# Three weight blocks in step at the entry of a stage, two of them split ahead into spare slots by GpSimd

### What is the reference?

```
# first block
h = h + rms_norm(mix, g_mix_post)            # mix = [...] @ w_out       (out1)
m = rms_norm(h, g_mlp_pre) @ w_up            # entry of stage mlp1
m = square(relu(m)) @ w_down
h = h + rms_norm(m, g_mlp_post)
gate = sigmoid(h @ w_ple_gate)               # entry of stage gate
h = h + gate * rms_norm(p @ w_ple_proj, g_ple)
# second block
hn = modulate(rmsnorm(h, norm_mix_g), shift, scale)
proj = hn @ w_in                             # entry of stage in2
...
x = x + g_m * (y @ w_out)                    # (out2)
hn = modulate(rmsnorm(x, norm_ffn_g), shift, scale)
u = hn @ w_up                                # entry of stage mlp2
```

### What was edited?

`next_two` becomes `next_three`: each new half tile goes through three blocks, the second and third each one tile behind the one before. Blocks 0 and 1 of the stage are split by GpSimd in the stage ahead into spare slots of the big memory (`split_spare`), and block 2 into its ring slot when that is free; block 3 is split once 12 of the 16 half tiles of x_lo are written. ScalarE splits no weights at the entries any more. In the gate stage, where the spare slots are four of those of the embedding, its tiles are loaded in four pieces, the last two after the second block is used. What in2 and mlp2 do is of the same form as what is shown for mlp1 and gate.

```diff
-    def split_low(pool, b):
+    def split_one(pool, b, used):
         slot = b % 2
+        pool.wait_ge(w_landed[slot], 16 * (b // 2 + 1))
+        pool.wait_ge(w_used, used)
+        nc.gpsimd.tensor_tensor(w_hi[:, slot, :], w_raw[:, slot, :], one.to_broadcast([P, S]),
+                                ALU.mult).then_inc(w_split, 1)
         pool.wait_ge(w_split, b * 2 + 1)
         nc.gpsimd.tensor_tensor(w_lo[:, slot, :], w_raw[:, slot, :],
                                 w_hi[:, slot, :].bitcast(F32), ALU.subtract).then_inc(w_split, 1)
-    def split_high(act, b):
-        ...
+    def split_spare(pool, b, spare):
+        raw = w_raw[:, b % 2, :].rearrange("q (a n) -> q a n", a=2)
+        high, low = spare
+        pool.wait_ge(w_landed[b % 2], 16 * (b // 2 + 1))
+        pool.wait_ge(w_split, b * 2)
+        nc.gpsimd.tensor_tensor(high, raw, one.unsqueeze(2).to_broadcast([P, 2, HALF]), ALU.mult).then_inc(w_split, 1)
+        pool.wait_ge(w_split, b * 2 + 1)
+        nc.gpsimd.tensor_tensor(low, raw, high.bitcast(F32), ALU.subtract).then_inc(w_split, 1)
...
-    def next_two(pe, g0, x_hi, x_lo, at_step, lag=2):
+    def next_three(pe, g0, spares, x_hi, x_lo, at_step, third=None):
         for c in range(2):
+            for i in range(10):
+                for u in range(3):
+                    k = i - u
+                    if not 0 <= k < 8:
+                        continue
+                    if c == 0 and k == 0:
+                        pe.wait_ge(w_split, (g0 + u) * 2 + 2)
+                        pe.wait_ge(*pair_free.at(min(u, 1) - 1))
+                        if u == 2 and third is not None:
+                            third()
+                    if u == 0:
+                        pe.wait_ge(*tile_lo.at(8 * c + k + 1))
+                    last = half_step(pe, ring_part(g0 + 2, k) if u == 2 else spare_part(spares[u], k),
+                                     x_hi, x_lo, k, 2 * u + c, c)
+                    if c == 1 and k == 7:
                         last.then_inc(w_used, 1)
                 if c == 0 and i in at_step:
                     at_step[i]()
...
     def out1_pool(pool):
         split_blocks(pool, GO + 2, GM)
-        split_low(pool, GM)
+        pool.wait_ge(*half_full.at(2))
+        for u in range(2):
+            split_spare(pool, GM + u, mlp1_spares[u])
...
     def mlp1_pool(pool):
-        split_low(pool, GM + 1)
-        split_blocks(pool, GM + 2, GM + 64)
+        split_one(pool, GM + 2, GM + 1)
+        pool.wait_ge(*tile_lo.at(12))
+        split_one(pool, GM + 3, GM + 2)
+        split_blocks(pool, GM + 4, GM + 64)
+        for u in range(2):
+            split_spare(pool, GG + u, gate_spares[u])
...
     def mlp1_scalar(act):
-        split_high(act, GM)
         residual_high(act, 0, 0, gain)
...
     def mlp1_tensor(pe):
-        next_two(pe, GM, x_hi, x_lo, {2: stat_1})
-        use_block(pe, GM + 2, GM % 2, 8, 1, x_hi, x_lo, 0, 2, 2, 4)
+        next_three(pe, GM, mlp1_spares, x_hi, x_lo, {2: stat_1})
         pe.wait_ge(*rstd_ready.at(4))
         pe.wait_ge(*square_added.at(8))
         half_stat(pe, 0)
...
     def gate_sync(sp):
...
-        for h in range(2):
-            sp.dma_start(emb[:, 4 * h:4 * h + 4, :], ...)
-        load_blocks(sp, GG + 4, GI + 3)
+        load_emb(0, loaded)
+        load_emb(2, loaded)
+        load_blocks(sp, GG + 4, GG + 5)
+        sp.wait_ge(w_used, GG + 4)
+        load_emb(4, emb_in)
+        load_emb(6, emb_in)
+        load_blocks(sp, GG + 5, GI + 3)
...
     def gate_tensor(pe):
-        next_two(pe, GG, x_hi, x_lo, {1: lambda: stat(13), 2: lambda: stat(14), 4: lambda: stat(15)})
-        dense(pe, GG + 2, 4, 8, 1, x_hi, x_lo, job0=2)
+        next_three(pe, GG, gate_spares, x_hi, x_lo, {1: lambda: stat(13), 2: lambda: stat(14), 4: lambda: stat(15)},
+                   lambda: pe.wait_ge(*rstd_ready.at(1)))
+        use_block(pe, GG + 3, (GG + 3) % 2, 8, 1, x_hi, x_lo, 0, 3, 1, 2)
+        dense(pe, GG + 4, 2, 8, 1, x_hi, x_lo, job0=4)
```

More of the change, by code:

```diff
@@ L234, in _program @@
     emb_stored = [F(f"emb_stored_{n}") for n in range(4)]
+    emb_in = F("emb_in")
     q_hi, q_landed = F("q_hi"), F("q_landed")
@@ L335, in split_low, with whole_spares @@
                                 w_hi[:, slot, :].bitcast(F32), ALU.subtract).then_inc(w_split, 1)
-    def split_high(act, b):
[L338 to L342, removed]
+    def split_spare(pool, b, spare):
[6 more added lines that the diff above has]
+        nc.gpsimd.tensor_tensor(low, raw, high.bitcast(F32), ALU.subtract).then_inc(w_split, 1)
+    def whole_spares(name, first):
+        t = [slots(f"{name}_{n}", first + n, 1, F32R, [P, 2, HALF])[:, :, :] for n in range(4)]
+        return (t[0], t[1]), (t[2], t[3])
     def product(pe, slot, at, nk, x_hi, x_lo, k0, banks, ks=None):
@@ L398, in half, with half_step, ring_part, spare_part @@
         return slice(c * HALF, (c + 1) * HALF)
-    def half_step(pe, slot, x_hi, x_lo, k, bank, c):
-        for n, (w, x) in enumerate(((w_hi, x_hi), (w_hi, x_lo), (w_lo, x_hi))):
-            last = nc.tensor.matmul(ps[:, bank, :], w[:, slot, k * P:(k + 1) * P], x[:, k, half(c)],
+    def half_step(pe, w_parts, x_hi, x_lo, k, bank, c):
+        high, low = w_parts
+        for n, (w, x) in enumerate(((high, x_hi), (high, x_lo), (low, x_hi))):
+            last = nc.tensor.matmul(ps[:, bank, :], w, x[:, k, half(c)],
                                     start=k == 0 and n == 0, stop=k == 7 and n == 2)
         return last
+    def ring_part(b, k):
+        return [w[:, b % 2, k * P:(k + 1) * P] for w in (w_hi, w_lo)]
+    def spare_part(spare, k):
+        return [w[:, k // 4, k % 4 * P:(k % 4 + 1) * P] for w in spare]
     def last_two(pe, g0, x_hi, x_lo, job, between, at):
@@ L416, in last_two @@
                         between()
-                    last = half_step(pe, (g0 + u) % 2, x_hi, x_lo, k, 2 * u + c, c)
+                    last = half_step(pe, ring_part(g0 + u, k), x_hi, x_lo, k, 2 * u + c, c)
                 last.then_inc(half_full.sem if c == 0 else w_used, 1)
-    def next_two(pe, g0, x_hi, x_lo, at_step, lag=2):
+    def next_three(pe, g0, spares, x_hi, x_lo, at_step, third=None):
         for c in range(2):
[L423 to L437, removed]
+            for i in range(10):
[13 more added lines that the diff above has]
+                    if c == 1 and k == 7:
                         last.then_inc(w_used, 1)
@@ L1317, in _program @@
     h_f = slots("hidden", 36, 4)
+    mlp1_spare = slots("mlp1_spare", 24, 8, F32R)
+    mlp1_spares = [tuple(mlp1_spare[:, 4 * u + 2 * n:4 * u + 2 * n + 2, half(0)] for n in range(2)) for u in range(2)]
+    gate_spare = [[slots(f"gate_spare_{u}_{n}", at_slot, 1, F32R, [P, 2, HALF])[:, :, :] for n, at_slot in enumerate(pair_at)]
+                  for u, pair_at in enumerate(((32, 36), (33, 37)))]
+    gate_spares = [tuple(t) for t in gate_spare]
     ada_raw = temp("ada_raw", 3, 2)
@@ L1457, in mlp1_scalar @@
             residual_high(act, k, 0, gain)
-            if k == 1:
-                split_high(act, GM + 1)
             if k == 3:
@@ L1647, in _program, with entry_pair @@
     sq_res = slots("residual_square", 24, 2)
+    EMB_AT = (2, 3, 6, 7, 0, 1, 4, 5)
+    in2_spares = whole_spares("in2_spare", 26)
+    def entry_pair(n):
+        return 2 if n == 2 else n % 2
     def gate_sync(sp):
@@ L1652, in gate_sync, with load_emb @@
         sp.dma_start(emb_rstd[:, 0, :], emb_dram[8, :, :]).then_inc(loaded.sem, 16)
-        for h in range(2):
-            sp.dma_start(emb[:, 4 * h:4 * h + 4, :], emb_dram[4 * h:4 * h + 4, :, :].rearrange("m p n -> p m n")
-                         ).then_inc(loaded.sem, 16)
-        load_blocks(sp, GG + 4, GI + 3)
+        def load_emb(k, flag):
+            sp.dma_start(emb[:, EMB_AT[k]:EMB_AT[k] + 2, :], emb_dram[k:k + 2, :, :].rearrange("m p n -> p m n")
+                         ).then_inc(flag.sem, 16)
+        load_emb(0, loaded)
[5 more added lines that the diff above has]
+        load_blocks(sp, GG + 5, GI + 3)
         sp.wait_ge(*dve_step.at(8))
@@ L1660, in gate_pool @@
     def gate_pool(pool):
[L1661 to L1664, removed]
+        split_one(pool, GG + 2, GG + 1)
+        pool.wait_ge(*tile_lo.at(12))
+        split_one(pool, GG + 3, GG + 2)
+        split_blocks(pool, GG + 4, GI)
+        pool.wait_ge(*residual_ready.at(16))
+        for u in range(2):
+            split_spare(pool, GI + u, in2_spares[u])
     def gate_square(act, k, c=None):
@@ L1680, in gate_scalar @@
         square(11)
-        split_high(act, GG)
         for k in range(8):
@@ L1685, in gate_scalar @@
                 square(12 + k)
-            if k == 3:
-                split_high(act, GG + 1)
             if k == 6:
@@ L1695, in gate_scalar @@
             act.wait_ge(*evac.at(k - 1))
-            nc.scalar.activation(gate[:, k % 2, :], pair(k % 2), ACT.Sigmoid).then_inc(pair_free.sem, 1)
```

(42 more changed lines are left out.)

### Where does the old version spend its time?

How to read it: one execution, slowest core, us unless ns; L and a number is a source line. 1 busy time by engine, 2 the same in 40 slices (tenths; PEclk the granted TensorE clock), 3 DMA queues, 4 the chain that set the end, 5 groups by cost and what they waited for, 6 DMA issues and landing times.

```text
span 3076.9 us, 34139 instructions
## 1 busy us (share of the span) xinstructions
PE 2952.5 (96%) x13230; PEld 2345.1 (76%) x13230; DVE 1580.1 (51%) x1566; ACT 795.4 (26%) x1062; POOL 1042.4 (34%) x466
## 2 busy tenths in 40 slices
PE   6999998899999999899999999999998999999998
PEld 5876676688888888677888866766886888888886
DVE  3629954734555555873332165555545333343356
ACT  2128953311212221331002133234013111111112
POOL 2330023344444444234444430410442344444342
PEclk9999999999999999899999989999999999999999
DMA  2121032112222222221313343421321111111112
GB/s 109 48 76 24 5 123 76 42 69 96 95 95 95 95 97 73 90 97 49 116 69 123 111 95 124 107 49 45 148 88 41 48 48 48 48 48 48 48 48 75
DMA packets 84976, 232.99 MB, mean 76 GB/s; under 512 B 19280, under 2 KB 27728, under 8 KB 84112
## 3 DMA queue, kind: packets, MB, share of 16 engines
q1 hardware_dynamic: 79584, 211.49, 20.9%
q10 hardware_dynamic: 5296, 20.19, 1.6%
HBM read 176.26 MB, written 28.05 MB: 66 GB/s over the span
## 4 chain that ended last, share of the span: by engine, by line
PE 72%; issue 12%; DVE 5%; POOL 2%; ACT 1%; DMA 0%; SPq 0%; POOLq 0%; DVEq 0%; ACTq 0%
PE ps L350 57%; PE ps L1219 3%; PE ps L2319 2%; PE ps L2292 2%; PE ps L1996 1%; PE ps L2333 1%; DVE stick_sp L971 1%; PE ps L2709 1%; POOL w_lo L318 1%; PE ps L403 1%; POOL w_hi L315 1%; DVE stick_sp_hi L982 1%; DVE stick_a L995 1%; PE ps L3197 1%; PE ps L1551 0%
## 5 line engine op out<-in xcount | busy, mean ns | idle before, releaser
L315 POOL TENSOR_TENSOR w_hi<-w_raw,inv_count 128x1024 fp32r<-128x1024 f32 x194 | 372.1, 1918 | 1653.5 <-PE ps L350 1011.7
L318 POOL TENSOR_TENSOR w_lo<-w_raw,w_hi 128x1024 fp32r<-128x1024 f32 x194 | 517.4, 2667 | 15.2
L350 PE MATMUL ps<-x_hi,w_hi 128*128 128x512 f32 x1152 | 359.4, 393 | 16.0 <-POOL w_lo L318 9.9
L350 PE MATMUL ps<-x_hi,w_lo 128*128 128x512 f32 x1152 | 356.9, 391 | 0.0
L350 PE MATMUL ps<-x_lo,w_hi 128*128 128x512 f32 x1152 | 356.8, 391 | 0.0
L350 PEld LDWEIGHTS ps<-x_hi,w_hi 128*128 128x128 f32 x1152 | 218.1, 190 | 64.1 <-issue 12.8
L350 PEld LDWEIGHTS ps<-x_lo,w_hi 128*128 128x128 f32 x1152 | 217.7, 189 | 45.7
L350 PEld LDWEIGHTS ps<-x_hi,w_lo 128*128 128x128 f32 x1152 | 217.7, 189 | 45.5
L350 PE MATMUL ps<-hidden_hi,w_lo 128*128 128x512 f32 x800 | 246.3, 389 | 0.0
L350 PE MATMUL ps<-hidden_hi,w_hi 128*128 128x512 f32 x800 | 246.3, 389 | 0.0
L350 PE MATMUL ps<-hidden_lo,w_hi 128*128 128x512 f32 x800 | 246.3, 389 | 0.0
(11 more groups left out here) (420 smaller groups left out, 5098.9 us busy)
## 6 DMA issues: line engine op xcount, KB each, us to landing
w_raw<-wall SPq DMA_DIRECT2D x217, 512.0 KB, 3.2
ada_raw<-wada SPq DMA_DIRECT2D x48, 512.0 KB, 4.2
gates_scratch<-gate_out ACTq DMA_DIRECT2D x16, 512.0 KB, 2.6
gate_in<-gates_scratch SPq DMA_DIRECT2D x8, 1024.0 KB, 7.4
residual<-x_t SPq DMA_DIRECT2D x8, 512.0 KB, 9.2
residual<-x_t SPq DMA_DIRECT2D x2, 2048.0 KB, 9.4
emb_scratch<-emb_out ACTq DMA_DIRECT2D x8, 512.0 KB, 2.6
embedding<-emb_scratch SPq DMA_DIRECT2D x2, 2048.0 KB, 12.5
```

The source lines that it names most:

```text
L315: nc.gpsimd.tensor_tensor(w_hi[:, slot, :], w_raw[:, slot, :], one.to_broadcast([P, S]), ALU.mult).then_inc(w_split, 1)
L318: nc.gpsimd.tensor_tensor(w_lo[:, slot, :], w_raw[:, slot, :], w_hi[:, slot, :].bitcast(F32), ALU.subtract).then_inc(w_split, 1)
L350: last = nc.tensor.matmul(ps[:, banks + c, :], lhs, x[:, k0 + k, c * HALF:(c + 1) * HALF], start=k == 0 and n == 0, stop=k == nk - 1 and n ...
```

### How long did it take before?

| | before |
|---|---|
| median of 3 runs | 3079.42 us |
| profiled execution, its span | 3078.65 us, 3076.9 us |
| PE busy | 2952.5 us (96%) |
| DVE busy | 1580.1 us (51%) |
| ACT busy | 795.4 us (26%) |
| POOL busy | 1042.4 us (34%) |
| one block by halves, 48 matmuls (chain, from 1340.35 us) | 11.13 us |
| granted clock, 521.7 to 531.7 us and 561.7 to 571.7 us (mlp1) | 0.66 and 0.83 |
| granted clock, 1253 to 1263 us and 1293 to 1303 us (gate) | 0.79 and 0.67 |
| DVE busy, 1263 to 1273 us (gate) | 3.31 us |
| w_hi of the third block begins: mlp1, gate, in2, mlp2 | 560.46, 1288.21, 1394.49, 2357.04 us |
| mlp_rstd Ln on ScalarE begins (mlp1) | 580.53 us |

### What was expected?

TensorE, busy 96% of the span, was taken as the bound, so only its idle stretches and low clock could give time. Gains of 5 + 12 + 7 + 7 = 31 us gave 3048 us, 8 times in 10 between 3034 and 3066.

### Faster or slower?

New time over old: 0.9969, so close to no change.

The changed kernel took 3068.73 us (median of 8 runs, 3067.66 to 3073.40) against 3078.84 us before (8 runs); the ratio is 0.9969, with a 95% interval of 0.9958 to 0.9980. It is faster by about 10 us, where 31 us were forecast and 3034 us to 3066 us were to hold it.

The account below looks back on a forecast made before the run.

Parts of the forecast that it names:

- 8 us that it held in reserve for the splits: At the four entries: 2 us a stage taken off the gain because GpSimd's splits hold VectorE up.
- Time can only come from TensorE's idle stretches and its low clock.: Whole kernel: TensorE busy 96% of the span; about 45 us idle at the four entries, with clocks of 0.66 to 0.83.
- The waits for a late w_lo go.: At the entries: the third block's wait for its low weight part, 2.4 to 3.8 us a stage, disappears.
- The third block's 11 us move under VectorE's chain, at most 14 us a stage with the wait.: At each entry: the third block's 11.13 us hide under VectorE's chain; with the w_lo wait, at most about 14 us.
- mlp1 gains only 5 us, since its fourth block waits for the mean square.: In mlp1: Ln, begun at 580.53 us after seven additions of 16.18 us, can come only some 5 us earlier.
- GpSimd's splits are priced with 2 us a stage, as both kernels have about two beside each chain.: Beside each VectorE chain: about two splits in both kernels, the new ones whole instead of half, costing 2 us a stage.
- The other side: delays of the statistics, the first x_lo and the last four half tiles.: At the entries: GpSimd's unbroken splitting delays these and, with late embedding pieces, ends at 3088 us; slower had chance 0.03.
- gate 12, in2 7, mlp2 7 us.: Forecast gains per stage: 12 us for gate, 7 us each for in2 and mlp2, where TensorE itself becomes the limit.
- The late pieces of the embedding hold back a weight load.: Part of the slower case: late embedding pieces delay a weight load, helping eat the gain; no size of its own.

### Why the forecast missed: faster as forecast, but a third of the size

**The main cause: GpSimd's new splits beside VectorE's chains gave back most of the gain.** With the splits of the four entries cut to an eighth of their width and all else as in the changed kernel, it took 3037.1 us and not 3068.7 us: they cost it 31.6 us. The kernel before, with its GpSimd splits of the first two blocks of each entry cut in the same way, went from 3077.8 to 3064.1 us: there they cost 13.6 us. The change therefore added about 18 us (15 us if the ratios to the kernel before are taken in place of the medians). The comparison is not quite even, since the third block's split was narrow in the changed kernel and whole in the one before. The kernel before with that one narrow as well was not run; it would most likely be faster yet, and the share that the change added smaller.

With every split whole the way from the kernel before to the changed one has two steps (medians in us; by the ratios to the kernel before the second is worth 8.0 us):

```
kernel before                                             3078.2
first two blocks split ahead; third block behind them     3077.5    -0.7
three blocks in step (the changed kernel)                 3068.7    -8.8
```

With narrow splits it goes like this:

```
kernel before                                             3077.8
splits of its first two blocks narrow                     3064.1   -13.6
split ahead, third block behind, all four blocks narrow   3043.4   -20.8
three blocks in step                                      3037.1    -6.3
entry splits at full width again                          3068.7   +31.6
```

The forecast missed by 21 us, and two of its steps share that. Without the 8 us that it held in reserve for the splits it was a gain of 39 us; with narrow splits the change gained 27.0 us (3064.1 to 3037.1), 12 less. And the whole splits took back about 18 us of that, 10 more than the reserve.

Step by step:

- *Time can only come from TensorE's idle stretches and its low clock.* The runs show nothing against it.
- *The waits for a late w_lo go.* They did: the 14.2 us over the span for blocks taken whole, and the 4.5 us for the first block of gate, fell to 1.8 us in all. But with whole splits this gained nothing by itself. With the first two blocks split ahead and the third still behind them the kernel took 3077.5 us against 3078.2 us: 13.8 us of waits for a statistic had come in place of 1.5 us, and the waits for x_lo had grown. With narrow splits the same arrangement was 20.8 us faster than the kernel before with narrow splits; how much of that comes from the third block's split, narrow in the one and whole in the other, was not measured.
- *The third block's 11 us move under VectorE's chain, at most 14 us a stage with the wait.* This step failed. Taking three blocks in step in place of two, with nothing else changed, was worth 8.8 us over all four stages with whole splits (3077.5 against 3068.7 us), and 6.3 us with narrow ones. The forecast compared TensorE's demand per half tile with VectorE's pace, 2.0 against 1.9 us, and took the third block for free. What a third block can fill is the idle time between the first tiles and the last: with two in step and narrow splits TensorE waited 20.9 us for x_lo and y_lo, and some 8 us of that lay ahead of the first tile (in in2 of the second) and were there with three in step as well. So 13 us in all were left to fill where, before deductions, 11 us a stage had been counted on.
- *mlp1 gains only 5 us, since its fourth block waits for the mean square.* The wait was named rightly, but mlp1 lost 2.8 us. TensorE, done early, idled 7.5 us for the mean square and went on at a granted clock of 0.50; and the fifth block's split, released early by the early end, lay beside the additions that TensorE waited for (12.66 us for seven, 9.20 us alone). This loss belongs to the three blocks in step and not to the entry splits: with those narrow TensorE still waited 7.2 us there, and with the third block behind the other two, all splits whole, there was no such wait and mlp1 came out 3.9 us shorter than in the changed kernel.
- *GpSimd's splits are priced with 2 us a stage, as both kernels have about two beside each chain.* This step failed as well. Before, the entries had eight instructions of GpSimd that split weights ahead of the third block. After, there are 32: sixteen of up to 3.25 us in the tail of the stage ahead, beside the additions that the first statistic hangs on (2.27 us in place of 0.68 us in gate), and sixteen for the third and fourth block beside the entry. TensorE waited 5.1, 6.5 and 2.2 us for the first statistics of gate, in2 and mlp2; with the splits narrow 1.5 us of this was left, all in gate. In reserve stood 8 us for all four stages; about 18 were added. Narrowing the splits of the first two blocks alone gave 19.9 us of the 31.6 us, narrowing those of the other two alone 10.8 us.
- *The other side: delays of the statistics, the first x_lo and the last four half tiles.* This was the mechanism, told as the unlikely case and priced only as one that eats everything. It was at work in the measured case as well.
- *gate 12, in2 7, mlp2 7 us.* In the traces 5.5, 0.6 and 4.1 us. With narrow splits they were 19.2, 9.4 and 8.2 us over the kernel before with its splits whole, and mlp1 then gained 3.2 us.
- *The late pieces of the embedding hold back a weight load.* No wait of TensorE for a weight block shows in gate after.

Three things are not settled: what the same splits would cost if they were laid where VectorE rests, which was not tried; what the kernel before would gain if its third block's split were narrow too; and how much of the 20.8 us is clock and how much waiting.

### What carries over to other kernels?

Work that is moved ahead on an engine "with time to spare" lands beside somebody: look at which operands the neighbour's instructions read, and at what hangs on them, before calling a slot free. Here a GpSimd pass over SBUF left the VectorE instructions with an operand in PSUM at 0.67 to 0.68 us and stretched additions with two SBUF inputs by 1 to 2 us, and a statistic hung on those. A filler under a chain can use the idle time between the chain's first links and its last at most: here, with the splits narrow, 13 us, of which 6.3 us came. And if the next thing waits for another chain, finishing early can buy an idle engine and a lower clock, as in mlp1.

### What did the runs show of the hardware that had not been expected?

- The blocking depends on VectorE's operands, as one stretch of 8 us shows: beside GpSimd's splits `mean_square<-mean_square,square` took 1.78 to 2.29 us, `down_sums<-down_sums,ps` 0.67 and 0.68 us.
- It works the other way too. In in2 the split of the fourth block met an unbroken run of two-input VectorE instructions of 0.75 us each, and took three times the 1.89 us of its like, while VectorE ran on unslowed for its first 3 us. This is the timeline of GpSimd in the kernel after:

```profile
1391.83 5.65 POOL L337 TENSOR_TENSOR w_hi<-w_raw,inv_count 128x1024 fp32r<-128x1024 f32 x1 [22.85 <-DVE x_lo L2085]
```

and of VectorE in the same time:

```profile
1392.33 0.75 DVE L2085 SCALAR_TENSOR_TENSOR x_lo<-x_modulated,ada,x_hi 128x512 fp32r<-128x512 f32 x1
1392.99 0.75 DVE L2079 SCALAR_TENSOR_TENSOR x_modulated<-residual,modulation,rstd 128x512 f32<-128x512 f32 x1
1393.66 0.75 DVE L2085 SCALAR_TENSOR_TENSOR x_lo<-x_modulated,ada,x_hi 128x512 fp32r<-128x512 f32 x1
```

  The last two VectorE instructions of the run took 3.05 us together. In mlp1 the same split took 2.94 us, and two VectorE instructions beside it and its follower took 2.38 and 2.87 us. So a split can give way to a dense chain as well as hold it up; what decides between the two is open. It fits that in in2 and mlp2 narrowing the third and fourth block's splits gained nothing (the entries measured 1.8 us worse and equal), in mlp1 and gate 6.8 and 8.7 us.
- In mlp1 of the changed kernel TensorE had no matmul for 7.5 us. The granted clock was 1.00 in the same stretch before and fell to 0.50 in this gap, and the four matmuls of the statistic behind it, at 0.50, kept TensorE busy for 3.75 us.
